# Scan over the own chunks as a product with a table of powers, x in contiguous pieces, stores of u and the GLU gate at other places in the order

### Which function is being tuned?

```python
h = _rms_norm(x, g_pre)
proj = jnp.einsum('bld,df->blf', h, w_in)
c_q, c_kv, k_rope, gate_mla, u_ssm, gate_ssm = jnp.split(proj, [s1, s2, s3, s4, s5], axis=-1)
mla_out = _mla(c_q, c_kv, k_rope, positions, g_q, w_uq, g_kv, w_ukv)
ssm_out = _s5(u_ssm, a_re, a_im, b_re, b_im, c_re, c_im, d_skip, log_step, w_glu)
mixed = jnp.concatenate([mla_out * jax.nn.silu(gate_mla),
                         ssm_out * jax.nn.silu(gate_ssm)], axis=-1)
out = jnp.einsum('blf,fd->bld', mixed, w_out)
return x + _rms_norm(out, g_post)
# in _s5
_, states = lax.associative_scan(_ssm_combine, (a_seq, bu), axis=1)
y = jnp.einsum('ghp,blgp->blgh', c_mat, states).real + d_skip * uf
val, gate = jnp.split(jnp.einsum('blc,cf->blf', gelu(y), w_glu), 2, axis=-1)
return val * jax.nn.sigmoid(gate)
```

### Which lines change?

Four things are altered.

- The scan over the eight own chunks of a group was three rounds of four short operations on VectorE, each behind the one before. It becomes four products of 128x512 (eight pairs, eight by eight chunks) with a table of powers that is zero above the diagonal, and two sums of 128x1024 down to 128x64. The table is the old one made longer; the three tables of steps on GpSimd go.
- x, the constants and the first two weight units lie in DRAM so that each of their transfers reads one contiguous stretch, and the constants and the first piece of x are issued ahead of the first weights.
- In the order of SyncE each store of u stands one weight unit further back, and each load of u2 one unit further back as well.
- The GLU's gate product comes ahead of the second and third part of the keys, the last `outputs` directly after the one before it, in a bank of its own, and the loads, the roundings and the activations follow this order.

```diff
 ORDER = (("u0", 1), ("u1", 1), ("q0", 2), ("u2", 1), ("q1", 2), ("u3", 1), ("gm0", 2), ("u4", 1), ("gm1", 2),
          ("u5", 1), ("gm2", 2), ("u6", 1), ("gm3", 2), ("u7", 1), ("gs0", 2), ("gs1", 2), ("gs2", 2), ("gs3", 2),
-         ("ckv0", 1), ("uq", 3), ("ckv1", 1), ("uk", 1), ("ckv2", 1), ("gate", 4), ("val", 4), ("osa", 4),
+         ("ckv0", 1), ("uq", 3), ("uk", 1), ("gate", 4), ("ckv1", 1), ("ckv2", 1), ("val", 4), ("osa", 4),
          ("osb0", 1), ("osb1", 1), ("uv", 1), ("osb2", 1), ("osb3", 1), ("oma", 4), ("omb", 4))
 
 FETCH = ("u0", "u1", "u2", "q0", "u3", "q1", "u4", "gm0", "u5", "gm1", "u6", "gm2", "u7", "gm3", "ckv0", "gs0", "gs1",
-         "gs2", "gs3", "ckv1", "uq", "ckv2", "uk", "gate", "val", "osa", "osb0", "osb1", "uv", "osb2", "osb3", "oma",
+         "gs2", "gs3", "uq", "uk", "ckv1", "gate", "ckv2", "val", "osa", "osb0", "osb1", "uv", "osb2", "osb3", "oma",
...
-Y_BANK = (2, 2, 6, 6)
+Y_BANK = (2, 2, 6, 7)
...
             def load_piece(u, j):
-                sp.dma_start(raw(u)[:, piece_cols(j)], a["units"][u, :, piece_cols(j)]).then_inc(piece_in[u][j], 16)
+                sp.dma_start(raw(u)[:, piece_cols(j)], a["first"][u, j]).then_inc(piece_in[u][j], 16)
 
             def load_x(n):
                 k0, k1 = X_PIECES[n]
-                sp.dma_start(x_cols[:, k0:k1], a["x_cols"][:, k0:k1]).then_inc(x_in[n], 16)
+                src = a["x_cols"][k0 // 2][:, k0 % 2:k0 % 2 + k1 - k0]
+                sp.dma_start(x_cols[:, k0:k1], src).then_inc(x_in[n], 16)
...
+            sp.dma_start(consts[:, 0:C_ID], a["consts"]).then_inc(S.consts_in, 16)
+            load_x(0)
             load_piece(0, 0)
-            sp.dma_start(consts[:, 0:C_ID], a["consts"][:, 0:C_ID]).then_inc(S.consts_in, 16)
-            load_x(0)
             load_piece(1, 0)
             load_x(1)
...
-            between = [(FIRST[f"u{b}"], 0, b) for b in range(BATCHES)]
-            between += [(max(FIRST[f"u{b}"] + 2, C_BEHIND[b - 2] if b >= 2 else 0), 1, b) for b in range(BATCHES)]
+            sp.dma_start(consts[:, C_ID:C_COLS], a["tables"]).then_inc(S.table_in, 16)
+
+
+            between = [(max(FIRST[f"u{b}"] + 1, FIRST["q0"]), 0, b) for b in range(BATCHES)]
+            between += [(max(FIRST[f"u{b}"] + 3, C_BEHIND[b - 2] if b >= 2 else FIRST["u2"]), 1, b)
+                        for b in range(BATCHES)]
...
-            ready(ACT.Sqrt)
-            round_unit(FIRST["ckv1"])
+            ready(ACT.Gelu_apprx_tanh)
 
 
             act.wait_ge(S.w_used, last("uq"))
             act.wait_ge(S.qscale_done, 1)
             act.activation(qn_rows[:, :], ps[:, 4], ACT.Copy, scale=q_scale[:, :]).then_inc(S.qn_rows_done, 1)
-            round_unit(FIRST["ckv2"])
             act.wait_ge(S.qnT_done, 1)
             act.activation(qn_t.rearrange("p r n -> p (r n)"), ps[:, 4], ACT.Copy).then_inc(S.qnT_evac, 1)
             act.wait_ge(S.qrT_done, 1)
             act.activation(qr_t.rearrange("p j n -> p (j n)"), ps[:, 5, 0:2 * P], ACT.Copy).then_inc(S.qrT_evac, 1)
+            act.wait_ge(S.y_sum, BATCHES)
+            act.activation(y_t[:, :, :], y_raw[:, :, :], ACT.Gelu_apprx_tanh).then_inc(S.gelu_done, 1)
+            ready(ACT.Sigmoid)
+            round_unit(FIRST["ckv1"])
             act.wait_ge(S.w_used, last("uk") + 1)
             act.wait_ge(S.x_done, GROUPS)
             act.activation(q_abs[:, 0], ps[:, 7], ACT.Copy).then_inc(S.qabs_act, 1)
             act.activation(q_abs[:, 1], ps[:, 4], ACT.Copy).then_inc(S.qabs_act, 1)
+            act.wait_ge(S.w_used, last("gate") + 1)
+            act.activation(sig[:, :], ps[:, 5], ACT.Sigmoid).then_inc(S.sig_done, 1)
+            round_unit(FIRST["ckv2"])
+            ready(ACT.Sqrt)
 
             def ck_square(t):
                 act.activation(lat_kv[:, t], ps[:, t, 0:KVR], ACT.Square, scale=inv_col[:, t:t + 1],
                                accum_out=kv_sq[:, t:t + 1]).then_inc(S.ck_sq, 1)
 
-            act.wait_ge(S.y_sum, BATCHES)
-            act.activation(y_t[:, :, :], y_raw[:, :, :], ACT.Gelu_apprx_tanh).then_inc(S.gelu_done, 1)
-            ready(ACT.Sqrt)
             act.wait_ge(S.w_used, last("ckv2") + 1)
             for t in range(TT):
                 ck_square(t)
             act.wait_ge(S.ck_sq, TT)
             act.activation(kv_root[:, :], kv_sq[:, :], ACT.Sqrt, bias=eps[:, :], scale=1.0 / KVR).then_inc(S.ck_root, 1)
...
-            ready(ACT.Sigmoid)
-            act.wait_ge(S.w_used, last("gate") + 1)
-            act.activation(sig[:, :], ps[:, 5], ACT.Sigmoid).then_inc(S.sig_done, 1)
...
+            link(pool.memset(fold8[:, :, :, L:2 * L - 1], 0.0))
+            fold_table(fold8[:, :, :, 0:L], pow8[:, 1:L + 1])
...
-                e, s_ = own_st[:, m % 2], sall[:, m % 2]
-                v.tensor_copy(e[:, :, :, 1:NOWN],
+                g, e, s_ = own_st[:, 0], own_st[:, 1], sall[:, m % 2]
+                v.tensor_copy(g[:, :, :, 1:NOWN],
                               s_[:, :, :, OWN - NOWN:OWN - 1].rearrange("p g r n -> p r g n")).then_inc(S.link, 1)
                 links[0] += 1
                 for o in range(2):
@@ -932,21 +928,22 @@
                                     blk_in[:, pairs], ALU.mult).then_inc(S.link, 1)
                     links[0] += 1
                 v.wait_ge(S.link, links[0])
-                link(v.tensor_reduce(e[:, :, :, 0], fo[:, :, :, :], AX.X, ALU.add))
+                link(v.tensor_reduce(g[:, :, :, 0], fo[:, :, :, :], AX.X, ALU.add))
+
+                shape = [P, GP, NOWN, NOWN]
+                product = xt.rearrange("p g r n -> p (g r n)").rearrange("p (g n r j) -> p g n r j", n=NOWN, r=2, j=NOWN)
+                for o in range(2):
+                    for r in range(2):
+                        at_ = fold8[:, GP * m:GP * m + 1, 1 - o + r, L - 1:L]
+                        by = bass.AP(tensor=at_.tensor, offset=at_.offset,
+                                     ap=[[PAIRS * 3 * (2 * L - 1), P], [3 * (2 * L - 1), GP], [-1, NOWN], [1, NOWN]])
+                        v.tensor_tensor(product[:, :, :, r], by, g[:, r].unsqueeze(2).to_broadcast(shape), ALU.mult
+                                        ).then_inc(S.link, 1)
+                        links[0] += 1
+                    v.wait_ge(S.link, links[0])
+                    link(v.tensor_reduce(e[:, o].rearrange("p g n -> p (g n)"),
+                                         product.rearrange("p g n r j -> p (g n) (r j)"), AX.X, ALU.add))
                 flat = xt.rearrange("p g r n -> p (g r n)")
-                for i in range(3):
-                    s = 1 << i
-                    n = NOWN - s
-                    shape = [P, 2, GP, n]
-                    t0, t1 = (flat[:, 128 * j:128 * j + 16 * n].rearrange("p (r g n) -> p r g n", r=2, n=n)
-                              for j in range(2))
-                    re = steps[:, i, 0, pairs].unsqueeze(1).unsqueeze(3).to_broadcast(shape)
-                    im = steps[:, i, 1:3, pairs].unsqueeze(3).to_broadcast(shape)
-                    v.tensor_tensor(t0, e[:, :, :, 0:n], re, ALU.mult).then_inc(S.link, 1)
-                    links[0] += 1
-                    tt(t1, e[:, 1::-1, :, 0:n], im, ALU.mult)
-                    tt(e[:, :, :, s:NOWN], e[:, :, :, s:NOWN], t0, ALU.add)
-                    tt(e[:, :, :, s:NOWN], e[:, :, :, s:NOWN], t1, ALU.add)
...
             fold(6)
             fold(7)
-            remainder(FIRST["ckv1"])
             group(3)
...
             skip(2)
+            skip(3)
+            remainder(FIRST["ckv1"])
             remainder(FIRST["ckv2"])
-            skip(3)
...
-                if m % 2:
-                    pe.wait_ge(S.y_sum, 2 * m)
+                if m == 1:
+                    pe.wait_ge(S.y_sum, 2)
...
             outputs(2)
-            keys(1)
+            outputs(3)
...
             pe.wait_ge(S.qnT_evac, 1)
+            pe.wait_ge(S.y_sum, BATCHES)
...
-            outputs(3)
-            keys(2)
-
 
             pe.wait_ge(S.gelu_done, 1)
             pe.wait_ge(S.qrT_evac, 1)
             for i in range(4):
                 rows(FIRST["gate"] + i, y_t, 2 * i, 5, 2, i == 0, i == 3)
+            keys(1)
+            keys(2)
...
-            "x_cols": np.ascontiguousarray(seen[tok].T.reshape(KT, P, SEQ).transpose(1, 0, 2)),
+            "x_cols": np.ascontiguousarray(seen[tok].T.reshape(KT // 2, 2, P, SEQ).transpose(0, 2, 1, 3)),
+            "first": first,
```

More of the change, by code:

```diff
@@ L186, in hybrid_layer @@
         o_inv = sb("o_inv", [P, 1])
-        fo = sb("fo", [P, 2, GP, 2 * BLK])
         at_h_own = room(4 * KT * OWN)
@@ L199, in hybrid_layer @@
         blk_in = sb("blk_in", [P, PAIRS, 2, BLK])
-        steps = sb("steps", [P, 3, 3, PAIRS])
-        at_fold8 = room(4 * PAIRS * 3 * L)
-        fold8 = sb("fold8", [P, PAIRS, 3, L], at_fold8)
+        at_fold8 = room(4 * PAIRS * 3 * (2 * L - 1))
+        fold8 = sb("fold8", [P, PAIRS, 3, 2 * L - 1], at_fold8)
         y_t = sb("y_t", [P, BATCHES, OWN], at_fold8)
@@ L247, in hybrid_layer @@
```

(40 more changed lines are left out.)

### Where does the old version spend its time?

The page is one execution under the profiler, slowest core; times in us unless marked ns, Lnnn a source line. Parts: engine busy times, 40 slices in busy tenths (PEclk is TensorE's granted clock), DMA queues, the critical chain, the costliest instruction groups (busy, mean ns, idle before and its releaser), DMA issues.

```text
span 314.0 us, 4817 instructions; the slowest of 8 cores (302.6 to 314.0 us)
## 1 busy us (share of the span) xinstructions
PE 275.7 (88%) x1644; PEld 178.8 (57%) x1644; DVE 172.3 (55%) x278; ACT 85.3 (27%) x140; POOL 122.3 (39%) x153
## 2 busy tenths in 40 slices
PE   0897999969999999959891995999999989999983
PEld 0564757648686776845760651887987343444321
DVE  2668639853271789983899989489001313312003
ACT  4559633043413012104100210502045322410001
POOL 3411788888687879673790360000000100000000
PEclk9999999969999999968998796999999999999997
DMA  6999952989997963089971699918575999999993
GB/s 123 320 224 339 302 177 80 297 251 335 288 340 204 296 168 119 0 246 258 325 251 65 206 262 318 383 56 272 215 268 171 335 318 351 317 327 340 353 379 120
DMA packets 21878, 78.49 MB, mean 250 GB/s; under 512 B 10080, under 2 KB 10080, under 8 KB 14688
## 3 DMA queue, kind: packets, MB, share of 16 engines
q1 hardware_dynamic: 21856, 78.21, 77.7%
HBM read 73.74 MB, written 4.46 MB: 249 GB/s over the span
## 4 chain that ended last, share of the span: by engine, by line
PE 43%; DMA 26%; DVE 19%; SPq 5%; issue 4%; ACT 1%; DVEq 1%; ACTq 0%
DMA w_raw<-in_units 12%; PE ps L1197 10%; DMA late<-in_late 10%; PE ps L1159 4%; PE ps L1232 4%; PE ps L1160 4%; PE ps L1161 4%; DMA more_raw<-in_units 4%; PE ps L1258 3%; SPq L433 3%; DVE xt L954 3%; DVE own_st L859 3%; PE ps L1260 3%; PE ps L1259 3%; PE ps L1401 2%
## 5 line engine op out<-in xcount | busy, mean ns | idle before, releaser
L1159 PE MATMUL ps<-h_hi,w_hi 128*128 128x512 f32 x128 | 53.4, 417 | 11.6 <-DVE h_lo L999 10.6
L1160 PE MATMUL ps<-h_lo,w_hi 128*128 128x512 f32 x128 | 51.6, 403 | 0.0
L1161 PE MATMUL ps<-h_hi,w_lo 128*128 128x512 f32 x128 | 51.5, 402 | 0.0
L1197 PE MATMUL ps<-w_raw,h_own 128*64 128x512 f32 (+1 forms) x192 | 42.7, 593 | 7.1 <-DMA w_raw<-in_units 7.1
L1159 PEld LDWEIGHTS ps<-h_hi,w_hi 128*128 128x128 f32 x128 | 25.1, 196 | 22.1 <-issue 17.1
L872 DVE TENSOR_TENSOR w_lo<-w_raw,w_hi 128x512 fp32r<-128x512 f32 (+3 forms) x20 | 28.7, 1445 | 15.4 <-ACT w_hi L533 12.4
L804 POOL TENSOR_TENSOR cw<-bbar,powers 128x512 f32<-128x512 f32 x16 | 24.2, 1514 | 28.6 <-PE ps L1216 27.3
L1197 PEld LDWEIGHTS ps<-w_raw,h_own 128*64 128x64 f32 x192 | 14.9, 154 | 28.8 <-issue 27.4
L1161 PEld LDWEIGHTS ps<-h_hi,w_lo 128*128 128x128 f32 x128 | 25.0, 196 | 5.6
L1160 PEld LDWEIGHTS ps<-h_lo,w_hi 128*128 128x128 f32 x128 | 25.1, 196 | 4.8
L1232 PE MATMUL ps<-u,mats 128*64 128x120 f32 x256 | 17.9, 303 | 9.9 <-DVE folded L910 9.9
(11 more groups left out here) (207 smaller groups left out, 423.6 us busy)
## 6 DMA issues: line engine op xcount, KB each, us to landing
w_raw<-in_units SPq DMA_DIRECT2D x40, 1024.0 KB, 10.7
more_raw<-in_units SPq DMA_DIRECT2D x11, 1024.0 KB, 24.7
w_whole<-in_units SPq DMA_DIRECT2D x4, 1024.0 KB, 21.6
u_scratch<-ev SPq DMA_DIRECT2D x8, 480.0 KB, 7.4
u<-u_scratch SPq DMA_DIRECT2D x8, 480.0 KB, 12.0
x_cols<-in_x_cols SPq DMA_DIRECT2D x7, 512.0 KB, 14.9
w_raw<-in_units SPq DMA_DIRECT2D x8, 256.0 KB, 11.7
w_raw<-in_units SPq DMA_DIRECT2D x2, 960.0 KB, 12.0
```

The source lines that it names most:

```text
L1159: pe.matmul(o, s_hi, m_hi, start=start, stop=False)
L1160: pe.matmul(o, s_hi, m_lo, start=False, stop=False)
L1161: return pe.matmul(o, s_lo, m_hi, start=False, stop=stop)
L1197: mm = pe.matmul(ps[OWN * e:OWN * e + OWN, bank, 0:n], x[:, k0 + k], raw(w)[:, at_:at_ + n], start=start and k == 0, stop=stop and k == pe ...
```

### How fast was the old version?

| | |
|---|---|
| timed runs, lowest / median / highest | 315.94 / 327.51 / 328.07 us |
| the profiled execution's own time | 315.7 us |
| its span on the slowest core | 314.0 us (the eight: 302.6 to 314.0) |
| PE busy | 275.7 us (88%) |
| DVE / ACT / POOL busy | 172.3 / 85.3 / 122.3 us |
| DMA | 78.49 MB, mean 250 GB/s |
| 0 to 25 us: PE busy, DMA | 14.74 us, 229 GB/s |
| 130 to 180 us: PE busy, granted clock | 39.30 us, 0.86 |
| 180 to 210 us: PE busy, granted clock | 25.97 us, 0.89 |
| 210 to 240 us: PE busy, DMA | 29.38 us, 233 GB/s |
| 257 to 277 us: PE busy, DMA | 19.82 us, 333 GB/s |
| PE waited for h_lo / folded / w_raw | 10.6 / 9.9 / 7.1 us |

### What was expected?

TensorE, busy 88% of its span, was taken as the bound. Terms of 6 + 2 + 1 + 1 + 1 = 11 us, rounded down to 9 for overlap, came off 315.7 us: 307 us, range 300 to 318.

### Did it help?

New time over old: 0.9643, so faster.

| | before | changed |
|---|---|---|
| median of the timed runs | 321.81 us (315.94 to 328.07, 4 runs) | 314.56 us (305.59 to 315.05, 4 runs) |
| ratio, with its 95% interval | | 0.9643 [0.9528, 0.9759] |
| profiled execution, own time | 315.7 us | 305.59 us |
| its slowest core | 314.0 us | 303.9 us |
| its mean core | 308.3 us | 301.3 us |

The time is 3.6% shorter. In the profiled executions the slowest core gained 10.1 us and the mean core 7.0 us: the cores also lie closer together.

A forecast was written before the change was run, and what follows sets the result against it.

The forecast's parts named there:

- 6 us for the new scan: VectorE's first two groups: about 3 us saved in each, 6 us of TensorE's 9.9 us of waits for folds.
- 3 us for stores and pieces: Transfers: 2 us of 7.1 us weight waits from moved stores, perhaps 1 us from contiguous pieces in the first 25 us.
- 1 us for the gate: End of the kernel: gate moved by four units, about 7.6 us of TensorE; fewer units left to fetch, 1 us won.
- 1 us for the clock: TensorE's low clock: with fewer stops it gives back 1 us.
- the store of the last block of u: Weight loads stood still from 161.92 until its issue at 174.00; one load now goes ahead, 2 us won.
- The size of the new scan: VectorE's four products and two sums: 5.1 us alone, up to 9.2 us beside GpSimd, taken as 7.5 us.
- gain nothing: VectorE's last two groups: the new scan was to save no time there.
- The price for it, 5.1 us: VectorE: time of the new scan's four products and two sums when they run alone, without GpSimd beside them.
- The way to a slower time: End chain without second keys as filler: 14 us lost against 7 won, 323 us; slower by over 2% given 0.09.
- the head: First 25 us, where DMA moved 229 GB/s: contiguous pieces may give 1 us.

### Why the forecast held its range, and where its reasons did not

The forecast was 307 us, with a range of 300 to 318, which is 2.8% less than the 315.7 us it started from; the profiled execution took 305.6 us, and the measured ratio is 0.9643, 3.6% less. The total was near and its largest term was wrong. It added 6 us for the new scan, 3 us for stores and pieces, 1 us for the gate and 1 us for the clock; on the mean core the runs gave 0.9 to 1.6 us for the scan, 5.4 us for the transfers and a loss of 1.6 us for the gate. That such errors nearly cancelled was luck.

**The main cause is the order and the layout of the transfers.** Put alone into the kernel before, with the old scan and the old gate, they bring the mean core from 306.7 to 301.3 us, as far as the whole change (301.3; all such spans are means over the cores at a granted clock of 0.95 or more). TensorE waited 11.1 us a core for weights before, 5.4 in the changed kernel, and 4.4 with the transfer parts alone; ahead of the first chunk products these waits fell from 4.4 us to none in both. The forecast gave 2 us to the stores and 1 us to the pieces.

**The place was wrong.** The forecast looked at the store of the last block of u, where weight loads stood still for 12 us. The bigger gain lay at the first two blocks. There, on the slowest core, the second half of the queries waited 3.03 us for a unit issued behind a store, and then ran at half the clock (3.68 us instead of 1.95 for 16 products); TensorE's granted clock in 45 to 70 us rose from 0.89 to 1.00. The wait was on all eight cores (2.0 to 3.1 us), the lower clock behind it on three. By the first chunk products, ahead of every scan, 7.3 us were won: 3.5 us are lost again there when the stores and loads of u go back to their old places, and the other 3.8 us come from the pieces and their order. With x, constants and first weights strided again in the new order 1.1 us are lost, so the contiguous layout alone is the smaller part.

**The scan term, 6 us off the waits for folds, fell.** Those waits were 8.6 us a core before and 8.4 after (9.9 and 7.9 on the slowest core). The size of the new scan was forecast well, 7.5 us against 7.7 and 7.6 in the first two groups. Two things were missed. First, the old scan took 7.5 and 9.8 us there on the mean core; 11.0 us was one group of the slowest core, and the forecast took that for two groups. Second, and larger, GpSimd runs beside VectorE, and a shorter or earlier scan leaves more of GpSimd's work for the products behind it: in the second group of the slowest cores, 1.23 and 1.29 us became 2.20 and 3.32. With the old scan put back, the mean core spans 302.2 us against 301.3; with the transfers changed and the gate in its old place it spans 301.3 us with the old scan and 299.7 with the new. So the new scan is worth 0.9 to 1.6 us. Part of that may be GpSimd's tables of steps, some 2 us of its work, which go with the old scan; the two were not tried apart. With GpSimd left to compute a quarter of its weights for six blocks, the second group took 13.5 us instead of 21.4, the waits for folds went to zero and the mean core spanned 290.0 us.

**The last two groups do not "gain nothing", they lose.** Without GpSimd the new scan is the slower one: 5.4 us against 3.7 in the last group, whose length grew from 10.5 to 12.2 us. The price for it, 5.1 us, stood in the forecast, but was not held against the old scan there.

**The gate was to win 1 us and costs 1.6 on the mean core.** With gate, last outputs and keys in the old order the mean core spans 299.7 us instead of 301.3. The four gate units are wanted ahead of the 17.9 us of the last keys instead of behind them, and TensorE waited 2.9 us for them on the slowest core, 2.6 on the mean; behind the keys, where fewer units remain to be fetched, 1.7 us come back. The way to a slower time that the forecast named, last outputs, GELU and gate in a chain with TensorE idle and late weights behind the later opening, was to cost 14 us. It did not come: the idle times in that chain were 0.36 and 0.36 us on the slowest core, and behind the last keys TensorE waited for no weights. What was late were the gate's own units. On the slowest core the two orders cannot be told apart (305.78 us in the old order, 303.9 and 305.59 in the new, single executions).

**The clock and the head were right in direction.** In 130 to 180 us the granted clock rose from 0.86 to 0.93 on the slowest cores. The norm started 1.5 us earlier (43.5 against 42.0), with the data strided but in the new order 0.9 us earlier (42.6); kernels with the same beginning differed by as much, 41.1 to 42.0 us, so this split is rough.

**What was not forecast at all** is that the slowest core gains more than the mean one: 10.1 against 7.0 us in the profiled executions. Cores at 0.95 or more spanned 301.6 to 313.0 us before, and the longest changed one spanned 303.9 against a mean of 301.3. With the transfer parts alone the longest was 305.1. Fewer waits for weights leave less for the cores to differ in; this is read from the spreads and was not tried by itself. Left open too is what scan and gate are worth on the slowest core: with the old scan its one comparable execution took 308.2 us, with the old gate 305.8, and the whole change 303.9 and 305.6.

### What carries over to other kernels?

Where one engine issues all transfers in one order, every store in that order is a wait for the engine that makes its data: look at each place where loads with free slots stand behind a store, the early ones first, and move the store behind the loads that could go. Before a chain on VectorE is reshaped, see what GpSimd does beside it: saved time may come back in the next operations, and the work to cut may be GpSimd's. Take the size of a wait from all cores, not from the slowest alone.

### What did the runs show of the hardware?

- Two products of 128x512 on VectorE took 1.29 us alone and between 3.1 and 3.7 us where GpSimd's products ran beside them throughout; a sum of 128x1024, with one input, took 1.22 us in both cases. GpSimd paid as well: its own product or sum of 128x512 took 1.3 to 1.4 us, and 3.13 us where VectorE made a remainder of 128x2048 beside it. The Trainium skill, "GPSIMD Engine Reference", section "Specifications", says that GpSimd shares its SBUF interfaces with VectorE, in contention with VectorE's instructions that run in a 2-port performance mode or have two SBUF inputs. The traces agree, in that the products slowed and the sums, with one input, kept their time. One input alone was no protection, though: a copy of 128x112 took 0.21 us alone and 1.29 us beside GpSimd. No run here shows in which mode it ran.
- On the slowest core a 3.03 us pause of TensorE was followed by the lower clock level for longer than the pause: the 16 products behind it took 1.7 us more, and the u products that came next began at 0.63 us each instead of 0.39. A pause does not always bring it: at the same place two other cores, with 2.34 and 2.42 us, also ran slower afterwards, and five did not, one of them after 3.09 us.
- The limits take turns. In the five kernels with the new store places and GpSimd at full work, the waits for weights lay between 3.5 and 5.4 us a core and those for folds and GpSimd together between 10.6 and 12.5; before, they were 11.1 and 9.6. Where the weights came sooner, more of the other two was seen.
